# Stage one of two fused transformer blocks: segment order, head norms, rotation, mask and weight buffers changed

### Which function is being tuned?

```python
xn = _rmsnorm(x, g_mix_norm[i])
proj = xn @ w_in[i]                 # seven segments of 512 columns:
# sb_q, sb_k, sb_v, r_q, r_k, r_v, r_g
q_a = _rmsnorm(_heads(sb_q, SB_HEADS), sb_q_gain[i])
k_a = _rmsnorm(_heads(sb_k, SB_HEADS), sb_k_gain[i])
y_a = _stick_breaking(q_a, k_a, _heads(sb_v, SB_HEADS))
q_b = _rope(_rmsnorm(_heads(r_q, RET_HEADS), ret_q_gain[i]), positions)
k_b = _rope(_rmsnorm(_heads(r_k, RET_HEADS), ret_k_gain[i]), positions) * (HEAD_DIM ** -0.5)
y_b = _retention(q_b, k_b, _heads(r_v, RET_HEADS))
y_b = _group_norm(y_b, ret_gn_gain[i], ret_gn_bias[i]) * jax.nn.silu(r_g)
x = x + jnp.concatenate([y_a, y_b], axis=-1) @ w_out[i]
hn = _rmsnorm(x, g_ffn_norm[i]).reshape(b * s, d)
x = x + _moe(hn, ...)               # 32 experts, top 4
gate = jax.nn.sigmoid(_rmsnorm(x, g_ple_norm[i]) @ w_ple_gate[i])
x = x + (p[i] @ w_ple_proj[i]) * gate
# then second_block: attention, SSD, gated feed-forward
```

```python
z = jnp.einsum('bhqd,bhkd->bhqk', qb, k).astype(jnp.float32) * scale
mask = kpos[None, :] < qpos[:, None]
lneg = jnp.where(mask, jax.nn.log_sigmoid(-z), 0.0)
tail = lax.cumsum(lneg, axis=3, reverse=True) - lneg
w = jnp.where(mask, jnp.exp(jax.nn.log_sigmoid(z) + tail), 0.0)
```

### What does the change do?

- The segments run in the order ret_q, ret_k, sb_q, sb_k, sb_v, ret_v, ret_g.
- ACT squares the first four segments straight from PSUM; DVE reduces the squares and scales from PSUM, for retention once plainly and once with the halves of each head swapped. Gains come as per-partition columns (from small products on PE) after the transposes.
- The rotation acts on transposed data (features on the partitions) in three steps of DVE per tensor, with sine and cosine for 256 positions; its frequencies lie in the early constants.
- The stick-breaking mask is a product of the identity with a matrix of 0 and -1e30, added to the scores in PSUM. The scale is in the q gain.
- Group norm: silu(g) times gain and silu(g) times bias are formed before the retention output is there.
- The low part of a piece is written over its raw slot; there are eight raw slots and four high buffers, and a slot is filled anew after its products, not after its low part. Four late pieces instead of three are split at the end of the experts, before the norm there.

The diff, cut to its core:

```diff
@@ -27,7 +27,7 @@
 HD = 64
 NH = 8
 NSEG = 7
-SEG_ORDER = (0, 1, 3, 2, 4, 5, 6)
+SEG_ORDER = (3, 4, 0, 1, 2, 5, 6)
 E = 32
 TOPK = 4
 CAP = 64
@@ -40,12 +40,12 @@
 EPS = 1e-6
 SLOT = 2048
 RING = 12
-RAW = 6
-BUF = 3
-EXPERT_SLOT = (2, 4, 0, 6, 8, 10)
+RAW = 8
+BUF = 4
+EXPERT_SLOT = (4, 6, 0, 2, 8, 10)
 UPS = 4
 PER_EXPERT = 6
-FIRST_LATE = 2
...
@@ -102,9 +104,7 @@
     c[:, C_LT:C_LT + P] = row < col
     c[:, C_GT:C_GT + P] = row > col
     c[:, C_ONE:C_ONE + P] = 1.0
-    c[:, C_SBM:C_SBM + P] = -(row < col).astype(np.float32)
-    c[:, C_SBM + P:C_SBM + 2 * P] = -1.0
-    c[:, C_SBM + 2 * P:C_SBM + 3 * P] = -(row < col).astype(np.float32)
+    c[:, C_NEG:C_NEG + P] = np.where(row < col, 0.0, -1e30)
     log_g = np.log(1.0 - 2.0 ** (-5.0 - np.arange(NH)))
...
@@ -115,7 +115,8 @@
         c[:, C_SLOT + p * P:C_SLOT + (p + 1) * P] = CAP * p + col % CAP
     c[:, C_EXP:C_EXP + E] = np.arange(E)
     half = HD // 2
-    c[:, C_FRQ:C_FRQ + half] = np.float32(10000.0) ** (-np.arange(half, dtype=np.float32) / half)
+    c[:, C_FRQ] = (np.float32(10000.0) ** (-np.arange(half, dtype=np.float32) / half))[i % half]
+    c[:, C_SGN] = np.where(i % HD < half, -1.0, 1.0)
     inv = np.float32(10000.0) ** (-np.arange(0, half, 2, dtype=np.float32) / np.float32(half))
     t, d = np.arange(T), i % HD
     place = np.where((d // half == 0)[:, None], (t // 64)[None, :], (t % 64)[None, :]).astype(np.float32)
...
@@ -261,14 +262,17 @@
         XN = area(2048, 2048)
         XNT = pair("XNT", 4096, 6144, 2048)
         PR = [area(8192 + 1024 * g, 1024) for g in range(NSEG)]
-        QKT = [area(15360 + 1024 * (s % 2), 1024) for s in range(4)]
+        QKT = [area(15360, 1024), area(16384, 1024), PR[3], PR[4]]
         YT = pair("YT", 17408, 8192, 2048)
         SBT = [area(19456 + 768 * j, 768) for j in range(4)]
         WR = area(19456, 3072)
         YB = PR[3]
+        GNB = area(10240, 1024)
         VECS = area(19456, P, NVEC)
         TMP = area(2048, 1024)
-        ROT = [area(3072 + 256 * j, 256) for j in range(4)]
+        SWP = area(3072, 1024)
+        ROT = area(19456, 1024)
+        COS, SIN, ANG, TURN = (area(14336 + T * j, T) for j in range(4))
 
         XNH, XNL = pair("XNS", 8192, 10240, 2048)
         XG = [area(4096 + 2048 * j, 2048) for j in range(2)]
@@ -328,7 +332,7 @@
 
 
         HIGH = [parts_at(f"w_high{i}", ring_byte + 4 * SLOT * (RAW + i), SLOT) for i in range(BUF)]
-        LOW = [parts_at(f"w_low{i}", ring_byte + 4 * SLOT * (RAW + BUF + i), SLOT) for i in range(BUF)]
+        LOW = [parts_at(f"w_low{i}", ring_byte + 4 * SLOT * i, SLOT) for i in range(RAW)]
 
         def slot(s):
             return ring[:, s * SLOT:(s + 1) * SLOT]
@@ -343,7 +347,7 @@
         def split_view(key):
 
             _, chunks, width = pieces[number[key]]
-            return [x[number[key] % BUF][:, 0:chunks * width].rearrange("p (k n) -> p k n", k=chunks) for x in (HIGH, LOW)]
+            return [x[:, 0:chunks * width].rearrange("p (k n) -> p k n", k=chunks) for x in (HIGH[number[key] % BUF], LOW[raw_slot(key)])]
 
         def chain(eng, name):
...
@@ -394,7 +400,7 @@
             def load(key):
                 n = number[key]
                 if n >= RAW:
-                    sp.wait_ge(sem("w_low"), n - RAW + 1)
+                    sp.wait_ge(sem("w_used"), place[keys[n - RAW]] + 1)
                 fetch(key)
 
             def fetch(key):
@@ -407,14 +413,13 @@
                 sp.dma_start(X[:, tb * D:(tb + 1) * D], a["x"][0, tb * P:(tb + 1) * P, :]).then_inc(sem(("x_in0", "x_in1")[tb]), 16)
             for key in keys[:3]:
                 load(key)
-            sp.dma_start(pos_i[:, :], a["positions"].rearrange("o (b p) -> p (o b)", p=P),
-                         allow_slow_non_contiguous=True).then_inc(sem("gains"), 16)
+            sp.dma_start(pos_i[:, :], a["positions"].to_broadcast([P, T])).then_inc(sem("gains"), 16)
             for at, name in GAINS:
                 n = a[name].shape[1]
                 sp.dma_start(bc[:, at:at + n], a[name].to_broadcast([P, n])).then_inc(sem("gains"), 16)
-            for at, name in SWAPPED:
-                dst = bc[:, at:at + HD].rearrange("p (i b j) -> p i b j", i=2, b=2)
-                src = a[name].to_broadcast([P, HD]).rearrange("p (i b j) -> p i b j", i=2, b=2)
+            for at, name, parts in SWAPPED:
+                dst = bc[:, at:at + HD].rearrange("p (i b j) -> p i b j", i=parts, b=2)
+                src = a[name].to_broadcast([P, HD]).rearrange("p (i b j) -> p i b j", i=parts, b=2)
                 for b in range(2):
                     sp.dma_start(dst[:, :, b, :], src[:, :, 1 - b, :]).then_inc(sem("gains"), 16)
             for key in keys[3:RAW]:
@@ -438,7 +443,7 @@
 
             for j, s in enumerate(EXPERT_SLOT):
                 if s < RAW:
-                    sp.wait_ge(sem("w_low"), max(n for n in range(late) if n % RAW in (s, s + 1)) + 1)
+                    sp.wait_ge(sem("w_used"), max(n for n in range(late) if n % RAW in (s, s + 1)) + 1)
                 else:
                     sp.wait_ge(sem("w_used"), before_experts)
...
@@ -594,29 +601,33 @@
             norm_T(0)
             takes("xnT", 0)
 
-            def seg(g, half):
+            def seg(g, half, between=None):
                 at = SEG_ORDER.index(g)
-                if half == 0 and at >= 2:
-                    pe.wait_ge(sem("proj_sb"), at - 1)
-                half_group("in", g, half, XNT, lambda tb: 2 * (at % 2) + tb)
+                if half == 0 and 2 <= at < 6:
+                    pe.wait_ge(sem("qk_scaled"), at - 1)
+                if half == 0 and at == 6:
+                    pe.wait_ge(sem("proj_sb"), 5)
+                half_group("in", g, half, XNT, lambda tb: 2 * (at % 2) + tb, between=between)
 
             def sb_z(b):
                 if b == 0:
-                    pe.wait_ge(sem("qkT"), 2)
+                    pe.wait_ge(sem("qkT"), 4)
                 else:
                     pe.wait_ge(sem("sb_z_read"), b)
                 for hh in range(2):
                     q = t3(QKT[0], 4)[64 * hh:64 * hh + 64, b, :]
                     k = t3(QKT[1], 4)[64 * hh:64 * hh + 64, b, :]
-                    nc.tensor.matmul(PS[:, 4 + hh, 0:256], k[:, 0:P], q, start=True, stop=True)
-                    ins = nc.tensor.matmul(PS[:, 4 + hh, 256:384], k[:, P:256], q[:, P:256], start=True, stop=True)
+                    nc.tensor.matmul(PS[:, 4 + hh, 0:256], k[:, 0:P], q, start=True, stop=False)
+                    nc.tensor.matmul(PS[:, 4 + hh, 0:P], ident, cc(C_NEG), start=False, stop=True)
+                    nc.tensor.matmul(PS[:, 4 + hh, 256:384], k[:, P:256], q[:, P:256], start=True, stop=False)
+                    ins = nc.tensor.matmul(PS[:, 4 + hh, 256:384], ident, cc(C_NEG), start=False, stop=True)
                 ins.then_inc(sem("sb_z"), 1)
 
             def sb_tail(b):
                 pe.wait_ge(sem("sb_m"), b + 1)
                 if b:
                     pe.wait_ge(sem("yt"), b)
-                m = t3(SBT[2], 2)
+                m = t3(SBT[1], 2)
                 for hh in range(2):
                     nc.tensor.matmul(PS[:, 6 + hh, 0:256], cc(C_GT), m[:, hh, 0:256], start=True, stop=False)
                     nc.tensor.matmul(PS[:, 6 + hh, P:256], cc(C_ONE), m[:, hh, 256:384], start=False, stop=True)
@@ -624,51 +635,62 @@
                 ins.then_inc(sem("sb_tail"), 1)
 
             def sb_pv(b):
-                pe.wait_ge(sem("sb_w"), b + 1)
-                w, v = t3(SBT[3], 2), t3(PR[2], 2)
+                pe.wait_ge(sem("sb_e"), b + 1)
+                w, v = t3(SBT[2 + b % 2], 2), t3(PR[2], 2)
                 for hh in range(2):
                     c0 = (2 * b + hh) * HD
                     nc.tensor.matmul(PS[64 * hh:64 * hh + 64, 6, 0:256], v[:, 0, c0:c0 + HD], w[:, hh, 0:256], start=True, stop=False)
                     ins = nc.tensor.matmul(PS[64 * hh:64 * hh + 64, 6, P:256], v[:, 1, c0:c0 + HD], w[:, hh, 256:384], start=False, stop=True)
                 ins.then_inc(sem("sb_pv"), 1)
 
-            for g in SEG_ORDER[:3]:
-                seg(g, 0), seg(g, 1)
-            pe.wait_ge(sem("ret_qk"), 1)
+            seg(3, 0)
+            pe.wait_ge(sem("gains"), GAINS_IN)
+            for j, at in enumerate((B_RQ, B_RQS, B_RK, B_RKS, B_SBQ, B_SBK, B_Q2, B_Q2S, B_K2, B_K2S)):
+                for odd in range(2):
+                    ins = nc.tensor.matmul(PS[64 * odd:64 * odd + 64, 4, j:j + 1], bc[:, at:at + HD], cc(C_ID, 1), start=True, stop=True)
+            ins.then_inc(sem("vecT_ps"), 1)
+            seg(3, 1)
+            seg(4, 0), seg(4, 1)
+            pe.wait_ge(sem("qk_scaled"), 1)
+            pe.wait_ge(sem("vecT"), 2)
+            half_transposes(PR[3], 4, "qkT_ps")
+            half_transposes(SWP, 6, "qkT_ps")
+            seg(0, 0), seg(0, 1)
+            pe.wait_ge(sem("qk_scaled"), 2)
+            pe.wait_ge(sem("qkT"), 1)
+            half_transposes(PR[4], 4, "qkT_ps")
```

(211 more changed lines are left out.)

28 lines of the change are left out of this document (16 added, 12 removed).

### What did one profiled run look like?

The page is one execution under the profiler, slowest core; times in us unless marked ns, Lnnn a source line. Parts: engine busy times, 40 slices in busy tenths (PEclk is TensorE's granted clock), DMA queues, the critical chain, the costliest instruction groups (busy, mean ns, idle before and its releaser), DMA issues.

```text
span 1716.6 us, 18450 instructions
## 1 busy us (share of the span) xinstructions
PE 1499.0 (87%) x7473; PEld 867.8 (51%) x7474; DVE 478.7 (28%) x812; ACT 418.0 (24%) x495; POOL 467.8 (27%) x360
## 2 busy tenths in 40 slices
PE   6876789998899888898888998888898989989997
PEld 4655543333333332333333332335796766789986
DVE  1767622111111111111111111213443266231111
ACT  4453301101010010101010010104544542343332
POOL 5853200000000000000000000005685452768894
PEclk9988969999999999999999999999998998989999
DMA  7621359999999999999999999997454222445540
GB/s 252 207 77 50 138 219 428 428 428 428 425 428 429 428 426 428 427 427 428 430 428 426 427 428 428 428 426 243 148 179 139 99 74 86 135 133 187 175 169 25
DMA packets 93029, 502.57 MB, mean 293 GB/s; under 512 B 9979, under 2 KB 40179, under 8 KB 68243
## 3 DMA queue, kind: packets, MB, share of 16 engines
q1 hardware_dynamic: 91536, 498.99, 72.2%
q10 hardware_dynamic: 1411, 2.36, 0.4%
HBM read 500.28 MB, written 1.05 MB: 292 GB/s over the span
## 4 chain that ended last, share of the span: by engine, by line
PE 48%; DMA 35%; DVE 10%; ACT 3%; issue 2%; SPq 2%; POOL 0%; ACTq 0%; DVEq 0%; PEldq 0%
DMA ring<-in_w_up_gate 34%; PE PS L750 13%; PE PS L494 8%; PE PS L495 8%; PE PS L496 8%; PE PS L768 4%; PE PS L719 1%; DMA cst<-consts 1%; SPq L414 1%; PE PS L1001 1%; PE PS L503 1%; SPq L403 1%; PE PS L792 0%; ACT w_high L1099 0%; POOL w_low L1949 0%
## 5 line engine op out<-in xcount | busy, mean ns | idle before, releaser
L1949 POOL TENSOR_TENSOR w_low<-ring,w_high 128x512 fp32r<-128x512 f32 (+1 forms) x356 | 467.6, 1346 | 1228.6 <-PEq L851 987.9
L750 PE MATMUL PS<-ring,arena 128*64 128x512 f32 x2048 | 461.9, 602 | 44.3 <-DMA ring<-in_w_up_gate 44.3
L750 PEld LDWEIGHTS PS<-ring,arena 128*64 128x64 f32 x2048 | 141.0, 138 | 349.3 <-issue 258.4
L768 PE MATMUL PS<-ring,arena 128*64 128x512 f32 x1024 | 226.8, 594 | 23.5 <-issue 23.5
L1099 ACT ACTIVATE w_high<-ring 128x2048 fp32r<-128x2048 f32 (+1 forms) x89 | 167.4, 1882 | 268.5 <-PE PS L496 245.8
L1209 ACT ACTIVATE arena<-arena 128x512 f32<-128x512 f32 x32 | 20.1, 630 | 789.3 <-DVE arena L1651 789.3
L1651 DVE TENSOR_SCALAR arena<-PS 128x512 f32<-128x512 f32 x32 | 22.1, 692 | 492.2 <-PE PS L750 492.2
L768 PEld LDWEIGHTS PS<-ring,arena 128*64 128x64 f32 x1024 | 84.7, 137 | 143.4 <-issue 143.4
L494 PE MATMUL PS<-w_high,XNT_h 128*128 128x512 f32 (+1 forms) x336 | 138.5, 412 | 18.7 <-POOL w_low L1949 8.3
L494 PE MATMUL PS<-XNT_h,w_high 128*128 128x256 f32 (+1 forms) x464 | 132.0, 285 | 3.9 <-DVE XNT_l L1394 3.9
L495 PE MATMUL PS<-w_low,XNT_h 128*128 128x512 f32 (+1 forms) x336 | 135.1, 402 | 0.0
(11 more groups left out here) (321 smaller groups left out, 1464.7 us busy)
## 6 DMA issues: line engine op xcount, KB each, us to landing
ring<-in_w_up_gate SPq DMA_DIRECT2D x128, 2048.0 KB, 24.9
ring<-in_w_down SPq DMA_DIRECT2D x64, 2048.0 KB, 22.4
ring<-in_w_in SPq DMA_DIRECT2D x35, 1024.0 KB, 5.4
ring<-in_w_gate_up SPq DMA_DIRECT2D x22, 1024.0 KB, 5.1
ring<-in_w_down SPq DMA_DIRECT2D x11, 1024.0 KB, 4.9
ring<-in_w_out SPq DMA_DIRECT2D x8, 1024.0 KB, 5.0
ring<-in_w_ple_gate SPq DMA_DIRECT2D x4, 1024.0 KB, 22.4
ring<-in_w_ssd_proj SPq DMA_DIRECT2D x4, 1024.0 KB, 5.0
```

The costliest lines, as they stand in the source:

```text
L750: ins = nc.tensor.matmul(PS[64 * (n % 2):64 * (n % 2) + 64, 4 + n // 2, :], x, w[:, n * 512:(n + 1) * 512], start=False, stop=c == KC - 1, ...
L768: ins = nc.tensor.matmul(PS[64 * n:64 * n + 64, 7, :], lhs, w[:, k, n * 512:(n + 1) * 512], start=(j, k) == (0, 0), stop=(j, k) == (1, 3))
L1949: ins = nc.gpsimd.tensor_tensor(LOW[m % BUF][:, at], slot(raw_slot(key))[:, at], HIGH[m % BUF][:, at].bitcast(F32), ALU.subtract)
```

### What were the times without the change?

| what | value |
|---|---|
| median of three runs | 1715.4 us |
| profiled execution, own time | 1718.42 us |
| its span | 1716.6 us |
| PE busy | 1499.0 us (87%) |
| DVE busy | 478.7 us (28%) |
| ACT busy | 418.0 us (24%) |
| POOL busy | 467.8 us (27%) |
| chain that ended last | PE 48%, DMA 35%, DVE 10%, ACT 3% |

### Did it help?

The edit hardly moved the run time (-0.37%).

The changed kernel takes 1710.93 us (median of 12 runs, 1705.3 to 1715.37), the kernel before 1715.47 us in the same comparison (12 runs, 1713.71 to 1716.9). The ratio is 0.9963, with a 95% interval of 0.9952 to 0.9975: 4.5 us or 0.37% faster. The forecast was 1696 us with a range of 1680 to 1709 us, so the direction held and the size did not. In the profiles PE is TensorE, DVE VectorE, ACT ScalarE and POOL GpSimd; a split is ACT's rounding of one weight piece to its high part.

The account below looks back on a forecast made before the run. Until the experts' first weights it took a chain over several engines as the bound, later the vector work. 19 us before retention's end plus 3 at the group norm minus 3 behind the experts gave 19 off: 1696 us, range 1680 to 1709.

Parts of the forecast that it names:

- The two waits of PE for DVE at the cumulative sums would go: Before retention: PE's idle 11.7 and 11.8 us, put down to the vector steps of the q and k rotations, were to go.
- PE would go from the fourth piece to the end of the tenth in 48 us, and be done at about 89 us: Projection: from near 41 us to about 89 us, as 40 us of products, 5 of transposes and 3 of waits.
- Each round of stick-breaking would take 12 to 15 us: Four rounds before retention: 5 us of softplus each, 1 us each for two vector steps, exponential and splits; 12 to 15 us.
- 64 us from there to the end of retention, at 153 us: From the tenth piece's end: 64 us to 153 us, against a reduction at 171.95 us before, so 19 us off.
- The group norm's tail would lose 3 us: Behind retention: about 3 us less, as the last product of 2.20 us and one more step move ahead of it.
- The experts pass on the whole gain: Expert stretch: fed by DMA at an even rate, it was to start earlier by the whole gain.
- 3 us given back behind the experts, for four splits ahead of the norm: Behind the experts: four splits instead of three, waiting for the last expert's slot, stand ahead of the norm, costing 3 us.
- Nothing else changes behind the experts: Behind the experts: the main forecast priced only the 3 us given back for four splits ahead of the norm.

Follow-up runs that it names:

- a kernel where it was 1.5 us again: Twelve one-column products with unread results put on PE ahead of the expert loop, against the kernel with the silu copy ahead: 1703.11 us, ratio 0.9921 to the kernel before.
- the second trace of the changed kernel: The changed kernel run once more with no edit, for a second trace: 1710.5 us, ratio 0.9961 to the kernel before.

### Why the kernel became only 4.5 us faster where 19 were forecast

The direction was right and the size was not: the forecast range of 1680 to 1709 us did not hold the 1710.93 us. The main cause of the missing time is the order of ACT's instructions ahead of retention: it left PE idle for 5.1 us, and the clock fell to half behind that; with one copy on ACT put earlier the kernel took 1696.05 us, against 1710.5 us. The 4.5 us that did come are from behind the experts, from the fourth high buffer. Times inside the kernel are read from one or two traces. Step by step:

- **The two waits of PE for DVE at the cumulative sums would go.** Right: 11.7 and 11.8 us became 0.7 and 2.7 us. DVE's busy time fell by 24 us.
- **PE would go from the fourth piece to the end of the tenth in 48 us, and be done at about 89 us.** The stretch was a little shorter than forecast (44 us), its start was not at 41 us but at 50.4: PE stood 8.6 us for the gain rows in the middle of the first segment, a wait that the forecast did not have, and finished at 95 us. With those small products moved behind the third piece, PE started the fourth at 44.35 us and the projection ended 3.7 us earlier, at 91.3 us. In that trace the gain was lost again, as the clock fell to 0.50 from about 128 to 141 us; the kernel took 1708.96 against 1710.5 us.
- **Each round of stick-breaking would take 12 to 15 us.** Right: the sums that end the rounds' vector work start at 107.1, 119.2, 134.3 and 146.3 us.
- **64 us from there to the end of retention, at 153 us.** This is the step that failed, and the main cause of the missing time. Retention ended at 173.4 us: 78 us. The forecast had no term for what follows when ACT's order leaves PE idle ahead of retention: it put both the wait and the half clock at nothing. ACT split two pieces (3.69 us) and loaded a table before it copied the segment that the third head's PSUM banks waited for; PE was idle for 5.1 us, its granted clock fell from 1.00 to 0.50, and all eight heads' products with v ran at the 1.2 GHz level: from their first product with v to the reduction behind them they took 17.7 us (155.7 to 173.4), in the kernel before 9.6 us (162.4 to 172.0). With the copy put ahead of the last exponential, and the two splits behind it, the kernel took 1696.05 us, 14.5 us less, the heads ran at 1.00, and x was complete at 187.1 in place of 201.9 us. With the order left alone and PE kept busy by twelve useless products in the wait, it took 1704.25 us, 6.3 us less: that part is the clock alone, and in the profile it brings x 9.4 us earlier. Together these show the cause, an order on ACT that costs 14.5 us by the medians and 14.8 at x, of which 6 to 9 are the clock and the rest the wait.
- **The group norm's tail would lose 3 us.** Nearly: from its first reduction to its last step it fell from 12.8 to 10.6 us. Of these 2.2 us about 1.4 were lost again, since PE was still at the first half of the output projection (to 185.4 us), which it had begun at half clock.
- **The experts pass on the whole gain.** Nearly: when the copy was put ahead, x came 14.8 us earlier and the last copy of expert outputs 12.2 us earlier (1163.7 against 1175.9 us). In the same two traces some 4 us more came behind the experts, where both kernels have the same code; that is not explained.
- **3 us given back behind the experts, for four splits ahead of the norm.** Right: 3.7 us (12.5 against 8.7 from the last copy to the first transpose); the four splits, 7.31 us in a row, all wait for the last expert's products. DVE's wait for PE's branch there, 5.9 against 1.5 us, looked like a second cost but stands beside the splits: in a kernel where it was 1.5 us again, the stretch still took 12.5 us.
- **Nothing else changes behind the experts.** Wrong, by 13.2 us the other way, and this is where the measured gain comes from. ACT's in-order queue had held the exponentials of the SSD stage behind splits that waited for PE; DVE waited 13.3 us for them. The fourth high buffer lets the split go earlier. With three-deep waiting restored for the pieces behind the experts, and all else kept, the time rose by 11.0 us (1696.05 to 1707.02), the stretch behind the experts by 14.1 us, and that wait was back at 13.2 us. The forecast read the fourth buffer as one more split ahead of the norm, and its waits nowhere else.

In one line: +0.5 in the first stage, +4.1 in the experts' stretch, +3.7 at its end and -13.2 behind it make the -4.9 us of the two profiled spans. What the experts' 4.1 us are stays open; the second trace of the changed kernel has only 0.8 us of them (974.1 against 973.3 us in the one trace of the kernel before), so they vary from run to run. That the kernel with the copy ahead lands on the forecast 1696 us is a coincidence of two misses, not a confirmation: the forecast had 22 us from the first stage and none behind the experts; the trace with the copy ahead has 12.6 us from the first stage (199.7 to 187.1), loses 3.3 in the experts' stretch and 3.7 at its end, and gains 17.2 behind it (534.9 to 517.6).

### What carries over to other kernels?

Where an engine takes its instructions in order, look at what stands ahead of each instruction that another engine waits for: a housekeeping step (here a split of weights for later) that waits for a free buffer holds up everything behind it, and one more buffer or another order can be worth more than the vector steps saved. Price a wait of PE with what follows it as well: here 5 us of waiting cost some 6 to 9 more because the work behind it ran at half the clock. A wait in the profile's list is worth its length only if nothing else ends at the same place or takes the gain back later: a wait at a branch went from 5.8 to 1.5 us and DVE then waited 4.8 us for ACT instead, and a projection that ended 3.7 us earlier had lost that again at the last exponential, through a fall of the clock that the kernel without that edit does not show. So an edit whose time does not move is to be followed through the trace, mark by mark, before the theory behind it is dropped.
